# Linear-attention mixers of a two-layer block rebuilt: feature-major keys, queries and gates, batched chunk updates and scores

## Chip, cores and metric

One core of a Trainium2 chip runs the whole program. The metric is the device time of one execution in microseconds (us).

## What is computed

A first block of two layers (256 tokens, width 1024, all f32), then a second block of two layers. Each layer of the first block runs four mixers on one projection of 14 parts, 3088 columns wide: a short convolution, a spatial gate and two gated linear attentions (GLA with 4 heads of 32 keys, HGRN2 with 4 heads of 64 keys, values 64 wide). The change is in the last two, which run this in chunks of 16 tokens:

```python
b = jnp.cumsum(log_a, axis=2)                      # within a chunk
scores = einsum('bnihk,bnjhk->bnhij', q * exp(b - b_ref), k * exp(b_ref - b))
o_intra = einsum('bnhij,bnjhv->bnihv', where(causal, scores, 0), v)
k_upd, decay = k * exp(b_last - b), exp(b_last[:, :, 0])
new_state = d[..., None] * state + einsum('bjhk,bjhv->bhkv', kc, vc)   # scan over 16 chunks
o_inter = einsum('bnihk,nbhkv->bnihv', q * exp(b), s_prev)
o = rms_norm(o_intra + o_inter, norm_g) * silu(r)  # norm over the 64 values of a head
```

The four mixers' outputs are joined, multiplied by `w_out`, gated and added to x. Layer 0 then has a dense feed-forward part, layer 1 a mixture of 8 experts. The second block (forgetting attention, sparse attention, feed-forward parts) is left as it is.

## The kernel before

The five engines have one instruction stream each, written out by hand, and meet through semaphores. SyncE (SP) streams all big weights in order, in sets of 128x3072 f32 (1.5 MB), through a ring of 7 slots; a set is sent for when the one 7 places ahead has been freed. In layer 0's mixers the eight sets of the input projection (IN) alternate with eight sets of the modulation weights (ADA), which VectorE (DVE) adds up (`modulation(0)` to `(7)`, `ada_add`, L1307 to L1316).

TensorE (PE) takes PSUM banks 0 to 3 in turn (`take`, L476); it waits until the unit four back was emptied, and before the change only DVE empties them (`full`, `out_of`). Banks 4 to 7 hold the output product (`out_product`, L664), half hh of token tile t in bank 4 + 2t + hh.

The mixers of a layer (PE L547 to L662, DVE L1340 to L1526, ACT L2229 to L2249) run like this. PE: low-rank gate (L552); 14 feature blocks of 128x256 (L565) from sets 0 to 4, the rest token-major, as 128 or 384 columns (L540); the gate sums (L530) and `w_gate` (L577) after set 0, the spatial product (L589) after set 6; six transposes of the keys (L598); then, for each token tile and block of keys, the state updates (L609), one matmul of 512 columns (8 chunks x 64 values) for each head, over a copy of the values that DVE masks by chunk (L1471) in two buffers; between these, k = 0 to 3 of the output product (L668); column sums of the modulation (L523) and gate sums (L530). DVE moves the updates to `st3` (L1459) and runs the scan over chunks, 15 steps of 3 (L1481). PE waits for it (`state_ready`, L627). Then for each token tile and head: scores (L641), the product of state and queries for all chunks (L652), masked scores times values (L636). DVE copies the scores through a causal mask (L1503), keeps of the 8 x 64 columns those of each token's own chunk (L1507), sums them (L1509) and adds the two parts (L1497). At the end DVE norms 128x1024 token-major (L1515 to L1525), PE turns the result (L500), DVE moves it (L1304), and k = 4 to 7 of the output product follow.

In the second block, L1107 is the scores of the compressed keys, L1169 the values of sparse attention; their rows serve only as prices. A matmul of f32 stands in the records as two weight loads (PEld) and two matmuls (PE), so "x48" is 24 matmuls.

Of the kernel before, what the change touches and what calls it, by code (L numbers as in the profile page):

```python
# [22 lines left out]
P = 128  # L23
T = 256
# [23 lines left out]
K3, Q3, CB, CC, CX, SU = 0, 3, 6, 8, 10, 12  # L48
FMB = 14
SV, V8, R8 = 0, 256, 768  # L50
TMW = 1280
# [3 lines left out]
_ORDER = [6, 11, 5, 10, 0, 1, 2, 3, 4, 7, 12, 9, 13]  # L55


def _columns():
    at, out = 0, {}
    for name, n in [  # L60
# [4 lines left out]
        ("w2c", 2 * 2 * HD), ("pe", 2 * 16), ("w_gate", 2 * P), ("a_bf", 1),  # L65
# [7 lines left out]
def _rows():  # L73
    at, out = 0, {}
    for name, n in [("og", 2 * 512), ("qk_g", 2 * HD), ("kc_g", HD), ("ks_g", HD), ("kw_g", HD),
                    ("bq_g", HD), ("b_bg", 48), ("inv", 8)]:
        out[name] = (at, n)
        at += n
    return out, at
# [86 lines left out]
def program(nc, ins, out):  # L166
    ctx = ExitStack()
    with ctx:
# [35 lines left out]
        sct = sb("sct", [P, 2, P])  # L204
# [40 lines left out]
        warm = stat(1)  # L245
        assert at_st[0] <= 512
# [8 lines left out]
        o8f = proj[:, CB * T:(CB + 4) * T]  # L255
        o8 = o8f.rearrange("p (a n) -> p a n", a=NT)
        vm = proj[:, CX * T:(CX + 4) * T].rearrange("p (a n) -> p a n", a=2)
        picked = scr[:, 0:NCH * HD]
# [10 lines left out]
        dec = yacc_b[:, 1536:1536 + 48].rearrange("p (b c) -> p b c", b=3)  # L269
        zc = yacc_b[:, 0:512].rearrange("p (b t) -> p b t", b=2)  # L270
        oc = yacc_b[:, 512:1024].rearrange("p (b t) -> p b t", b=2)
# [67 lines left out]
        first_unit = []  # L339

# [80 lines left out]
        def _(pool):  # L421
# [33 lines left out]
            g.count_on(pool.memset(sct[:, :, :], 0.0), "consts")  # L455
            for l in range(DEPTH):
# [3 lines left out]
                                            base=0, pattern=[[0, 4], [1, P]], channel_multiplier=-1), "ws_ready")  # L460

# [10 lines left out]
        def _(pe):  # L472
# [3 lines left out]
            def take():  # L476
# [6 lines left out]
            def filled(ins):  # L483
                ins.then_inc(sems("filled"), 1)

            def release(ins, n):

                ins.then_inc(sems(f"free{n % NSLOT}"), 1)

            def all_out():  # L490

                pe.wait_ge(sems("evacuated"), g.units)
# [11 lines left out]
            def norm_t(src=x, by=diag):  # L504

                first_unit.append(g.units)
                for t in range(NT):
                    g.wait("xn_ready")
                    for u in range(KD // 2):
                        b = take()  # L510
# [36 lines left out]
            def mixers(l):  # L547
# [7 lines left out]
                low_rank = g.units  # L555

                for s, n in enumerate(at["in", l]):
                    landed(pe, n)
                    w = slot(n).rearrange("p (k n) -> p k n", k=KD)
                    for blk in range(3):  # L560
                        fb = 3 * s + blk
                        if fb < FMB:
                            b = take()
                            for k in range(KD):
                                last = mm(b[:, 0:T], w[:, k, blk * P:(blk + 1) * P], h_t[:, k, :],  # L565
                                          start=(k == 0), stop=(k == KD - 1))
                            if blk == 2:
                                release(last, n)
                            else:
                                filled(last)  # L570
                    if 3 * s + 2 >= FMB:
                        tok_product(n, 2 * P if s == 4 else 0, P if s == 4 else COLS)
                    if s == 0:

                        b = take()
                        pe.wait_ge(sems("evacuated"), low_rank)
                        filled(mm(b[:, 0:T], col("w_gate", l * P, P)[0:16, :], gl, start=True, stop=True))  # L577

                        gate_sums(mod_sum[0] if l else adac)
                    if s == 6:  # L580
# [12 lines left out]

                g.wait("ku_ready")
                for t in range(NT):
                    b = take()
# [1984 lines left out]
```

## Time and profile before

| | us |
|---|---|
| median of 3 runs | 2618.18 (2616.41 to 2618.45) |
| the profiled execution | 2616.07 |
| its span in the trace | 2614.5 |
| PE busy | 2438.5 (93% of the span) |
| DVE busy | 786.4 (30%) |
| ACT busy | 307.0 (12%) |

The span runs from the first to the last instruction; 1.6 us of the execution lie around it. A view of stretches (windows) gives, for a part of the span, the busy time of each engine with the instructions in brackets, then PEclk, the mean clock that TensorE was granted (1.00 is 2.4 GHz, 0.50 is 1.2 GHz), and the DMA engines' share and rate. Matmuls overlap, so a group's "mean ns of one" is the length of one record and not its price; the price is busy time by count.

### The profile page before, as it was taken

How to read it: one execution, taken by the hardware profiler on the slowest of the kernel's cores; microseconds unless marked ns; L12 is line 12 of the kernel's file. 1: busy time of each engine (PE TensorE's matmuls, PEld its weight loads, DVE VectorE, ACT ScalarE, POOL GpSimd, SP SyncE). 2: the span in 40 equal slices, each digit the busy share in tenths (PEclk: the TensorE clock that was granted, in tenths of full speed). 3: DMA queues.
4: the chain of work that ended last, by engine and by line, in shares of the span. 5: the costliest groups of instructions: out<-in, count | busy, mean ns of one | idle time of the engine just before them, and what ended most of it. 6: DMA issues, size and time to landing. Idle time of an engine off the chain costs nothing.

```text
span 2614.5 us, 30114 instructions
## 1 busy us (share of the span) xinstructions
PE 2438.5 (93%) x12442; PEld 1679.6 (64%) x12442; DVE 786.4 (30%) x1665; ACT 307.0 (12%) x801; POOL 6.1 (0%) x31
## 2 busy tenths in 40 slices
PE   3988999998879999999999999989899999779999
PEld 2734677783466667667666666655757775546776
DVE  5576223435630001001100111034621213681212
ACT  1200100110010000000000000020211112151111
POOL 0000000000000000000000000000000000000000
PEclk9995999999589999999999999999899999799999
DMA  9730457720059997998899889953124343303440
GB/s 407 282 147 0 159 219 309 300 97 0 0 224 389 383 385 300 381 384 360 326 381 381 335 354 380 380 240 142 49 91 151 145 161 128 121 1 121 145 161 24
DMA packets 55404, 584.70 MB, mean 224 GB/s; under 512 B 6256, under 2 KB 6512, under 8 KB 8432
## 3 DMA queue, kind: packets, MB, share of 16 engines
q1 hardware_dynamic: 53424, 577.73, 55.7%
q10 hardware_dynamic: 1856, 5.21, 0.5%
q8 instruction: 92, 1.51, 0.2%
q14 instruction: 32, 0.26, 0.0%
HBM read 581.86 MB, written 1.05 MB: 223 GB/s over the span
## 4 chain that ended last, share of the span: by engine, by line
PE 88%; DVE 9%; issue 1%; ACT 1%; DMA 1%; SPq 0%; DVEq 0%; ACTq 0%
PE bank L694 18%; PE bank L812 16%; PE bank L708 8%; PE bank L823 8%; PE bank L839 8%; PE bank L540 7%; PE bank L668 4%; PE bank L856 4%; PE bank L565 4%; PE bank L652 2%; PE bank L513 1%; PE bank L801 1%; PE bank L641 1%; PE bank L879 1%; PE bank L609 1%
## 5 line engine op out<-in xcount | busy, mean ns | idle before, releaser
L694 PE MATMUL bank<-h_t,ring 128*128 128x256 f32 x2112 | 470.9, 382 | 2.2 <-DVE h_t L1278 1.4
L694 PEld LDWEIGHTS bank<-h_t,ring 128*128 128x128 f32 x2112 | 404.9, 192 | 83.5 <-issue 28.6
L812 PEld LDWEIGHTS bank<-scr,ring 128*128 128x128 f32 x3584 | 409.0, 192 | 63.6 <-issue 63.6
L812 PE MATMUL bank<-scr,ring 128*128 128x128 f32 x3584 | 424.0, 277 | 2.3 <-issue 2.3
L1702 DVE TENSOR_TENSOR scr<-bank,scr 128x128 f32<-128x128 f32 x168 | 49.0, 291 | 763.8 <-ACT scr L2282 763.8
L708 PE MATMUL bank<-ring,proj 128*128 128x512 f32 x528 | 237.4, 593 | 0.5 <-DVE proj L1564 0.4
L823 PE MATMUL bank<-ring,scr 128*128 128x512 f32 x448 | 216.2, 605 | 0.0
L839 PE MATMUL bank<-ring,scr 128*64 128x256 f32 x1792 | 205.8, 382 | 0.0
L839 PEld LDWEIGHTS bank<-ring,scr 128*64 128x64 f32 x1792 | 123.7, 137 | 99.0 <-issue 42.4
L1556 DVE SCALAR_TENSOR_TENSOR proj<-bank,cols,proj 128x254 f32<-128x254 f32 (+1 forms) x176 | 76.8, 478 | 349.3 <-ACT proj L2261 344.7
L540 PE MATMUL bank<-ring,h_t 128*128 128x384 f32 (+1 forms) x576 | 167.4, 452 | 0.2 <-DVE scr L1830 0.2
L708 PEld LDWEIGHTS bank<-ring,proj 128*128 128x128 f32 x528 | 100.3, 190 | 100.4 <-issue 94.8
L2282 ACT ACTIVATE scr<-bank 128x128 f32<-128x128 f32 x168 | 46.5, 277 | 883.5 <-PE bank L812 600.4
L540 PEld LDWEIGHTS bank<-ring,h_t 128*128 128x128 f32 x576 | 101.6, 191 | 63.0 <-issue 1.6
L823 PEld LDWEIGHTS bank<-ring,scr 128*128 128x128 f32 x448 | 76.5, 190 | 73.9 <-issue 73.9
L668 PE MATMUL bank<-ring,ym_t 128*128 128x512 f32 x256 | 117.2, 615 | 4.2 <-DVE ym_t L1304 3.4
L856 PE MATMUL bank<-ring,scr 128*64 128x512 f32 x448 | 108.5, 605 | 0.0
L565 PE MATMUL bank<-h_t,ring 128*128 128x256 f32 x448 | 97.6, 380 | 0.0
L668 PEld LDWEIGHTS bank<-ring,ym_t 128*128 128x128 f32 x256 | 49.5, 197 | 70.7 <-issue 65.2
L565 PEld LDWEIGHTS bank<-h_t,ring 128*128 128x128 f32 x448 | 85.1, 190 | 13.0 <-issue 1.8
L2261 ACT ACTIVATE proj<-bank,cols 128x256 f32<-128x256 f32 x88 | 44.8, 559 | 317.7 <-PE bank L694 317.7
L1314 DVE SCALAR_TENSOR_TENSOR scr<-ring,st,scr 128x3072 f32 (+1 forms) x21 | 71.7, 3412 | 0.2
(414 smaller groups left out, 1687.8 us busy)
## 6 DMA issues: line engine op xcount, KB each, us to landing
ring<-in_stream SPq DMA_DIRECT2D x366, 1536.0 KB, 8.1
gate<-in_b_ada ACTq DMA_DIRECT2D x3, 512.0 KB, 10.0
x<-in_x ACTq DMA_DIRECT2D x1, 1024.0 KB, 11.8
out<-x SPq DMA_DIRECT2D x4, 256.0 KB, 2.0
cols<-in_cols SPq DMA_DIRECT2D x1, 963.5 KB, 6.1
rows<-in_rows ACTq DMA_DIRECT2D x1, 732.0 KB, 13.2
ws<-in_sgu_w ACTq DMA_DIRECT2D x2, 256.0 KB, 7.7
proj<-in_b_ada ACTq DMA_DIRECT2D x1, 512.0 KB, 5.1
```

The costliest lines, as they stand in the source:

```text
L540: last = mm(b[:, 0:width], h[:, k, t * P:(t + 1) * P], w[:, k, lo:lo + width], start=(k == 0), stop=(k == KD - 1))
L565: last = mm(b[:, 0:T], w[:, k, blk * P:(blk + 1) * P], h_t[:, k, :], start=(k == 0), stop=(k == KD - 1))
L652: filled(mm(b[:, c0 * HD:NCH * HD], la[rs, blk, t * P:(t + 1) * P], st3[rs, blk, t * NCH + c0 - 1:(t + 1) * NCH - 1, :], start=True, stop= ...
L668: last = mm(bank[4 + 2 * t + hh][:, :], ym_t[:, k, t * P:(t + 1) * P], slot(n)[:, k % 3 * D + hh * 512:k % 3 * D + (hh + 1) * 512], start= ...
L694: last = mm(b[:, u * T:(u + 1) * T], w[:, u, k, :], h_t[:, k, :], start=(k == 0), stop=(k == KD - 1))
L708: last = mm(bank[4 + 2 * t + hh][:, :], actb[:, j % 4, t * P:(t + 1) * P], slot(n)[:, 2 * KD * P + hh * 512:2 * KD * P + (hh + 1) * 512], ...
L812: last = mm(bank[i][:, u * CAP:(u + 1) * CAP], w[:, u, k, :], hg[:, k, 0:CAP], start=(k == 0), stop=(k == KD - 1))
L823: last = mm(bank[4 + hh][:, :], act_h[:, i, :], slot(n)[:, 2 * KD * P + hh * 512:2 * KD * P + (hh + 1) * 512], start=(q == 0 and i == 0), ...
L839: last = mm(bank[2][i * CAP_L:(i + 1) * CAP_L, 0:2 * P].rearrange("p (u f) -> p u f", u=2), hg[:, k, CAP:GCOL], w[i][:, :, k, :], start=(k ...
L856: last = mm(bank[6 + hh][i * CAP_L:(i + 1) * CAP_L, :], turned_l[:, i * CAP_L:(i + 1) * CAP_L], slot(n)[:, 2 * KD * P + hh * 512:2 * KD * ...
L1314: i = v.scalar_tensor_tensor(out=dst, in0=slot(n), scalar=c1, in1=dst, op0=ALU.mult, op1=ALU.add)
L1556: v.scalar_tensor_tensor(out=buf[:, j % 4, d:T], in0=bk[:, u * T:(u + 1) * T - d], scalar=wk, in1=buf[:, j % 4, d:T], op0=ALU.mult, op1=AL ...
```

## The change

Projected columns are put in another order: keys and queries (sets 0 and 1), then all token-major columns (sets 2 and 3), then the convolution's, the spatial gate's and the output gates' (r, g) blocks, 18 feature blocks in all. ScalarE (ACT) empties the feature blocks (with a sigmoid or silu on the way), DVE the token-major units. Keys are turned after set 3. State updates use rows of 32 tokens (2 chunks): ACT writes two copies of the values with one chunk of each pair zeroed (`vm2`), and 64 matmuls of 128 columns go to banks 4 to 7, two token tiles one behind the other; DVE and ACT each empty two banks. All 16 score matmuls run after set 5 into the same banks; DVE masks them with 4 instructions into `sct`, which POOL has zeroed. After set 7 the output is summed in PSUM feature-major (`heads_out`): 16 matmuls of masked scores, 120 matmuls of 16 columns with the state as weights. The norm is ACT squares, one matmul with a block-of-ones matrix for each bank, ACT root, DVE reciprocal. Both halves of the output product follow; the turn of the output is gone. `sct` and `o8` in proj are gone, and the norm after the experts takes `diag_u`.

The diff's core (8 blanks taken off at the left; what stands as removed elsewhere is in the functions above):

```diff
-K3, Q3, CB, CC, CX, SU = 0, 3, 6, 8, 10, 12
-FMB = 14
-SV, V8, R8 = 0, 256, 768
-TMW = 1280
+K3, Q3, CC, CX, CB, SU, R8 = 0, 3, 6, 8, 10, 12, 14
+FMB = 18
+SV, V8 = 0, 256
+TMW = 768
 _SIZES = [256, 256, 256, 256, 256, 128, 128, 256, 16, 256, 256, 256, 256, 256]
 _STARTS = [sum(_SIZES[:i]) for i in range(len(_SIZES))]
-_ORDER = [6, 11, 5, 10, 0, 1, 2, 3, 4, 7, 12, 9, 13]
+_ORDER = [6, 11, 5, 10, 4, 7, 12, 1, 2, 0, 3, 9, 13]
...
+zc = zf.rearrange("p (b t) -> p b t", b=2)
+oc = proj[:, 512:1024].rearrange("p (b t) -> p b t", b=2)
+vm2 = ym_all[:, 0:4 * 512].rearrange("p (a h c v) -> p a h c v", a=NT, h=8, v=HD)
+sct = yacc_b.rearrange("p (b n) -> p b n", b=4)
+osq = scr[:, m0 + 1536:m0 + 2560].rearrange("p (j n) -> p j n", j=2)
+orc = scr[:, m0:m0 + 1024].rearrange("p (j n) -> p j n", j=2)
+diag_u = proj[:, D:D + 2 * P].rearrange("p (a n) -> p a n", a=NT)
...
+        pool.wait_ge(sems("u_full"), 2 * (l + 1))
+        g.count_on(pool.memset(yacc_b, 0.0), "sct_zero")
...
+    def take(who="dve"):
         if g.units >= 4:
-            pe.wait_ge(sems("evacuated"), g.units - 3)
+            event, n = evac_at[g.units - 4]
+            pe.wait_ge(sems(event), n)
+        made[who] += 1
+        evac_at.append(("evacuated" if who == "dve" else "evacuated_act", made[who]))
+        units_of[who].append(g.units)
+        g.units += 1
...
+        def feature_block(n, fb, blk):
+            b = take("act")
+            block_unit[l, fb] = g.units - 1
+            w = slot(n).rearrange("p (k n) -> p k n", k=KD)
+            for k in range(KD):
+                last = mm(b[:, 0:T], w[:, k, blk * P:(blk + 1) * P], h_t[:, k, :],
+                          start=(k == 0), stop=(k == KD - 1))
+            if blk == 2:
+                release(last, n)
+            else:
+                filled(last)
...
+            event, n = evac_at[keys_turned[0]]
+            pe.wait_ge(sems(event), n)
+            pe.wait_ge(sems("vm_ready"), 4 * (l + 1))
+            for t in range(NT):
+                if t:
+                    pe.wait_ge(sems("u_out_dve"), 4 * l + 2)
+                    pe.wait_ge(sems("u_out_act"), 4 * l + 2)
+                for blk in range(3):
+                    hs, kd = heads(blk)
+                    for i, h in enumerate(hs):
+                        for r in range(4):
+                            rs = slice(32 * r, 32 * r + 32)
+                            last = mm(bank[4 + r][i * kd:(i + 1) * kd, blk * P:(blk + 1) * P],
+                                      kut[rs, t, blk * P + i * kd:blk * P + (i + 1) * kd],
+                                      vm2[rs, t, h, :, :], start=True, stop=True)
+                last.then_inc(sems("u_full"), 1)
+        def chunk_scores():
+            g.wait("qs_ready")
+            pe.wait_ge(sems("u_out_dve"), 4 * l + 4)
+            pe.wait_ge(sems("u_out_act"), 4 * l + 4)
+            for h in range(8):
+                blk, i, kd = head_at(h)
+                rs = slice(i * kd, (i + 1) * kd)
+                for t in range(NT):
+                    ts_ = slice(t * P, (t + 1) * P)
+                    c = t * T + h // 4 * P
+                    last = mm(bank[4 + h % 4][:, c:c + P], ks[rs, blk, ts_], qs[rs, blk, ts_],
+                              start=True, stop=True)
+            last.then_inc(sems("scores8"), 1)
+        def heads_out():
+            pe.wait_ge(sems("sct_ready"), 4 * (l + 1))
+            g.wait("qe_ready")
+            g.wait("state_ready")
+            def place(h, lo, n):
+                c = h // 4 * T + lo
+                return bank[6 + h % 4 // 2][h % 2 * HD:(h % 2 + 1) * HD, c:c + n]
+            for t in range(NT):
+                for hs in (range(0, 4), range(4, 8)):
+                    for h in hs:
+                        c = t * T + h // 4 * P
+                        mm(place(h, t * P, P), pt[:, t, V8 + h * HD:V8 + (h + 1) * HD], sct[:, h % 4, c:c + P],
+                           start=True, stop=False)
+                    for c in range(max(1, t * NCH), (t + 1) * NCH):
+                        for h in hs:
+                            blk, i, kd = head_at(h)
+                            rs = slice(i * kd, (i + 1) * kd)
+                            last = mm(place(h, c * CH, CH), st3[rs, blk, c - 1, :],
+                                      la[rs, blk, c * CH:(c + 1) * CH],
+                                      start=False, stop=(c == (t + 1) * NCH - 1))
+            last.then_inc(sems("o_full"), 1)
...
+            if s in (2, 3):
+                tok_product(n, 0, COLS)
+            else:
+                for blk in range(3):
+                    feature_block(n, 3 * (s if s < 2 else s - 2) + blk, blk)
+                    if s == 0 and blk == 0:
+                        b = take()
+                        pe.wait_ge(sems(low_rank[0]), low_rank[1])
+                        filled(mm(b[:, 0:T], col("w_gate", l * P, P)[0:16, :], gl, start=True, stop=True))
...
+            elif s == 3:
+                turn_keys()
+                keys_turned[0] = g.units - 1
+            elif s == 4:
+                chunk_updates()
+            elif s == 5:
+                chunk_scores()
+            elif s == 6:
...
+        heads_out()
...
+        for j in range(2):
+            pe.wait_ge(sems("sq_ready"), 2 * l + j + 1)
+            b = take("act")
+            root_unit[l, j] = g.units - 1
+            filled(mm(b[:, :], bones[:, :], osq[:, j, :], start=True, stop=True))
+        g.wait("half_ready")
+        out_product(at["out", l], range(KD // 2), lambda: pe.wait_ge(sems("heads_read"), 2 * (l + 1)))
         g.wait("o8_ready")
-        to_features(lambda t, k: o8[:, t, k * P:(k + 1) * P], 4)
-        all_out()
         out_product(at["out", l], range(KD // 2, KD))
...
+        if before_second is not None:
+            before_second()
...
+        def have(*blocks_):
+            for fb in blocks_:
+                by_act(block_unit[l, fb])
...
         g.done(v.tensor_scalar(qs[:, 0, :], la[:, 0, :], 0.0, None, ALU.min), "z_ready")
-        gate_out(l, 0, bias_next if l else gate)
         modulation(0)
-        projected(1)
-        g.done(v.tensor_scalar(pf[:, Q3, :], pf[:, Q3, :], 32.0 ** -0.5, None, ALU.mult))
-        g.wait("sig_ready")
...
+        have(K3 + 1, K3 + 2)
         for j in range(2):
             g.done(v.tensor_scalar(pf[:, K3 + 1 + j, :], pf[:, K3 + 1 + j, :], oml_l[l][:, j:j + 1],
                                    lb_l[l][:, j:j + 1], ALU.mult, ALU.add), "f_ready" if j else None)
+        gate_out(l, 0, bias_next if l else gate)
...
-        projected(3)
+        have(Q3 + 2)
         g.wait("exp_ready")
         g.done(v.tensor_tensor(qs, pf[:, Q3:Q3 + 3, :], qs, ALU.mult))
         g.done(v.tensor_tensor(ks, pf[:, K3:K3 + 3, :], ks, ALU.mult), "qs_ready")
-        modulation(3)
-        projected(4)
         g.wait("exp2_ready")
         g.done(v.tensor_tensor(pf[:, K3:K3 + 3, :], pf[:, K3:K3 + 3, :], la, ALU.mult), "ku_ready")
+        tokens_out(0)
         g.done(v.tensor_tensor(la, pf[:, Q3:Q3 + 3, :], bsum, ALU.mult), "qe_ready")
-        modulation(4)
-        projected(5)
+        modulation(3)
         for t in range(NT):
             g.done(v.bn_stats(bnst[:, 6 * t:6 * t + 6], pt[:, t, SV:SV + GW]))
...
             g.done(v.tensor_scalar(pt[:, t, SV:SV + GW], pt[:, t, SV:SV + GW], mv[:, 2 * t:2 * t + 1],
                                    rstd[:, t:t + 1], ALU.subtract, ALU.mult),
                    "sv_ready" if t == NT - 1 else None)
+        tokens_out(1)
+        g.done(v.tensor_copy(pev, ones1), "v8_ready")
+        for t in range(NT):
+            out_of(v.tensor_copy(kut[:, t, :], full()[:, 0:384]))
+        modulation(4)
...
+        for t in range(NT):
+            dve.wait_ge(sems("u_full"), 2 * l + t + 1)
+            for r in range(2):
+                g.done(v.tensor_copy(st3[:, :, t * NCH + 2 * r:t * NCH + 2 * r + 2, :],
+                                     bank[4 + r][:, 0:384].rearrange("p (b c v) -> p b c v", b=3, v=HD)),
+                       "u_out_dve")
+        dve.wait_ge(sems("u_out_act"), 4 * (l + 1))
...
+        g.wait("sct_zero")
+        dve.wait_ge(sems("scores8"), l + 1)
+        for b in range(4):
+            g.done(v.copy_predicated(sct[:, b, :].rearrange("p (n i) -> p n i", n=4),
+                                     okm[:, :].unsqueeze(1).to_broadcast([P, 4, P]),
+                                     bank[4 + b][:, :].rearrange("p (n i) -> p n i", n=4)), "sct_ready")
         modulation(5)
-        projected(6)
...
+        have(CX + 1)
...
+        have(CB + 1)
         g.done(v.tensor_tensor(ym_t[:, 0:2, :], pf[:, CB:CB + 2, :], oc, ALU.mult))
+        modulation(6)
...
+        have(SU + 1)
         g.done(v.tensor_tensor(ym_t[:, 2:4, :], pf[:, SU:SU + 2, :], oc, ALU.mult), "half_ready")
-        modulation(6)
-        projected(7)
-        g.done(v.tensor_copy(pev, ones1), "r_in")
         modulation(7)
-        for t in range(NT):
-            out_of(v.tensor_copy(kut[:, t, :], full()[:, 0:384]))
...
+        for j in range(4):
+            have(R8 + j)
+            g.done(v.tensor_scalar(pf[:, R8 + j, :], pf[:, R8 + j, :], col("og", 2 * l + j // 2, 1), None,
+                                   ALU.mult))
         columns_out(l, 1)
         gate_out(l, 1, gate)
...
+        for j in range(2):
+            by_act(root_unit[l, j])
+            g.done(v.reciprocal(orc[:, j, :], orc[:, j, :]))
+            g.done(v.tensor_tensor(osq[:, j, :], bank[6 + j][:, :], orc[:, j, :], ALU.mult), "heads_read")
+            g.done(v.tensor_tensor(ym_t[:, 4 + j:8:2, :], osq[:, j, :].rearrange("p (n t) -> p n t", n=2),
+                                   pf[:, R8 + j:R8 + 4:2, :], ALU.mult), "o8_ready" if j else None)
...
+        block_out(K3)
...
+        g.done(a(ks[:, 0, :], ks[:, 0, :], ACT.Ln, bias=ones1), "zl_ready")
+        block_out(K3 + 1, ACT.Sigmoid)
+        block_out(K3 + 2, ACT.Sigmoid)
         g.wait("f_ready")
         g.done(a(la[:, 1:3, :], pf[:, K3 + 1:K3 + 3, :], ACT.Ln), "la_ready")
+        block_out(Q3, scale=32.0 ** -0.5)
+        block_out(Q3 + 1)
+        block_out(Q3 + 2)
...
+        g.wait("v8_ready")
+        for t in range(NT):
+            for c in range(2):
+                a(vm2[:, t, :, c, :], pt[:, t, V8:V8 + 512].rearrange("p (h v) -> p h v", v=HD), ACT.Copy,
+                  scale=parity[:, c:c + 1]).then_inc(sems("vm_ready"), 1)
+        for fb in (CC, CC + 1, CX):
+            block_out(fb)
+        for t in range(NT):
+            act.wait_ge(sems("u_full"), 2 * l + t + 1)
+            for r in (2, 3):
+                a(st3[:, :, t * NCH + 2 * r:t * NCH + 2 * r + 2, :],
+                  bank[4 + r][:, 0:384].rearrange("p (b c v) -> p b c v", b=3, v=HD), ACT.Copy
+                  ).then_inc(sems("u_out_act"), 1)
+        for fb in (CX + 1, CB, CB + 1, SU, SU + 1):
+            block_out(fb)
+        for j in range(4):
+            block_out(R8 + j, ACT.Silu)
         g.done(a(warm, ones1, ACT.Sqrt))
-        root(P, 16)
+        act.wait_ge(sems("o_full"), l + 1)
+        for j in range(2):
+            a(osq[:, j, :], bank[6 + j][:, :], ACT.Square).then_inc(sems("sq_ready"), 1)
+        for j in range(2):
+            a(orc[:, j, :], full()[:, :], ACT.Sqrt, bias=epsc, scale=1.0 / HD
+              ).then_inc(sems("evacuated_act"), 1)
```

## Rows read from the trace of the kernel before

**Rows 1.** The page: busy tenths and granted clock in 40 slices, chain by engine.
```profile
PE   3988999998879999999999999989899999779999
...
DVE  5576223435630001001100111034621213681212
...
PEclk9995999999589999999999999999899999799999
...
PE 88%; DVE 9%; issue 1%; ACT 1%; DMA 1%; SPq 0%; DVEq 0%; ACTq 0%
```

**Rows 2.** Windows, layer 0's mixers: projections, updates, scan, heads, norm, output product.
```profile
56.50:147.20 90.70, 90.64 (x394) 68.10 (x395) 52.20 (x71) 14.16 (x17) 0.63 (x1) 1.00 0.74 281
147.20:182.70 35.50, 27.94 (x69) 8.33 (x67) 19.61 (x26) 3.83 (x4) 0.00 (x0) 0.90 0.44 175
182.70:194.50 11.80, 7.09 (x37) 4.55 (x37) 11.02 (x47) 0.00 (x0) 0.00 (x0) 0.81 0.00 0
194.50:241.10 46.60, 46.55 (x95) 22.41 (x95) 34.14 (x65) 0.00 (x0) 0.00 (x0) 0.50 0.00 1
241.10:253.40 12.30, 2.56 (x11) 1.97 (x11) 10.01 (x13) 0.42 (x2) 0.00 (x0) 0.50 0.00 0
253.40:269.90 16.50, 16.50 (x34) 7.25 (x35) 4.76 (x10) 2.37 (x7) 0.00 (x0) 0.85 0.07 10
```

**Rows 3.** Windows, layer 1's mixers: the sum of the same six stretches.
```profile
sum 207.00, PE 186.71 PEld 111.62 DVE 106.65 ACT 20.77 POOL 0.00; mean PE 31.12 PEld 18.60 DVE 17.77 ACT 3.46 POOL 0.00
```

**Rows 4.** Timeline of PE: start, length, line, shapes (weights, moving), count.
```profile
60.12 10.63 PE L565 MATMUL bank<-h_t,ring 128*128 128x256 f32 x48
...
135.42 1.09 PE L589 MATMUL bank<-ws,proj 128*64 128x128 f32 x16
...
163.55 3.70 PE L668 MATMUL bank<-ring,ym_t 128*128 128x512 f32 x8
...
182.70 3.73 PE L523 MATMUL bank<-ones,scr 128*128 128x1 f32 x32
...
2276.99 7.01 PE L1107 MATMUL bank<-scr 64*128 64x15 f32 x64 [0.85 <-DVE scr L2037]
```

**Rows 5.** Windows, the stretch of L1107, and groups of PE at both clocks.
```profile
2277.00:2283.80 6.80, 6.80 (x64) 6.80 (x66) 0.00 (x0) 0.00 (x0) 0.00 (x0) 0.50 0.00 0
...
L523 PE MATMUL bank<-ones,proj 128*128 128x1 f32 x32 | 7.0, 352 | 43.1 <-DVE proj L1314 43.1
...
L1169 PE MATMUL bank<-proj,scr 128*64 128x128 f32 x192 | 13.2, 273 | 0.0
...
L530 PE MATMUL bank<-proj,ones 128*128 128x512 f32 x4 | 2.0, 619 | 0.0
```

**Rows 6.** Chain in order of time: start, length, engine, line, count.
```profile
196.81 0.66 PE bank L636 x2
197.47 0.72 PE bank L641 x2
...
253.38 16.42 PE bank L668 x32
```

**Rows 7.** Groups of DVE, ACT and POOL, forms kept apart.
```profile
L1481 DVE SCALAR_TENSOR_TENSOR scr<-scr,yacc 128x64 f32<-128x64 f32 x45 | 10.2, 281 | 0.5
...
L1357 DVE COPY proj<-bank 128x384 f32<-128x384 f32 x6 | 3.3, 554 | 6.3 <-PE bank L540 6.3
...
L1338 DVE TENSOR_TENSOR gate<-bank,gate 128x512 f32<-128x512 f32 x4 | 2.8, 692 | 0.5 <-PE bank L530 0.3
...
L2237 ACT ACTIVATE scr<-proj 128x512 f32<-128x512 f32 x1 | 0.6, 630 | 0.0
...
L450 POOL MEMSET rmask<- 128x256 f32 x1 | 0.3, 312 | 0.1
...
L1247 DVE RECIPROCAL st<-st 128x1 f32<-128x1 f32 x14 | 2.3, 164 | 8.9 <-ACT st L2190 8.9
...
L1240 DVE RECIPROCAL st<-st 128x32 f32<-128x32 f32 x3 | 1.1, 353 | 3.8 <-ACT st L2190 3.8
```

More of the change, by code:

```diff
@@ L557, in mixers @@
+                keys_turned = [0]
                 for s, n in enumerate(at["in", l]):
                     landed(pe, n)
[L559 to L570, printed above, removed]
@@ L1051, in shared_kv @@
                                   start=(i == 0), stop=(i == 15))
[L1052 removed]
+                        if tile in (11, 23):
+                            last.then_inc(sems(f"free{n % NSLOT}"), 1)
+                        elif tile == 31:
                             release(last, n)
@@ L1522, in mixers @@
-                for t in range(NT):
-                    g.done(v.tensor_tensor(o8[:, t, :], o8[:, t, :], row("og", l * 512, 512), ALU.mult))
-                g.wait("r_ready")
-                g.done(v.tensor_tensor(o8, o8, pt[:, :, R8:R8 + 512], ALU.mult), "o8_ready")
-                features_out(4, 4)
+                for j in range(2):
[4 more added lines that the diff above has]
+                                           pf[:, R8 + j:R8 + 4:2, :], ALU.mult), "o8_ready" if j else None)
@@ L2138, in _ @@
             g.done(v.memset(lb_l[0], 0.0))
+            for j in range(2):
+                g.done(v.tensor_reduce(parity[:, j:j + 1], cmask[:, j:NCH:2], AX, ALU.add),
+                       "parity_ready" if j else None)
             for l in range(DEPTH):
@@ L2229, in mixers, with full, block_out @@
             def mixers(l):
+                def full():
+                    u = units_of["act"][g.units]
+                    g.units += 1
+                    event, count = filled_at[u]
+                    act.wait_ge(sems(event), count)
+                    return bank[u % 4]
+                def block_out(fb, func=ACT.Copy, scale=1.0):
+                    a(pf[:, fb, :], full()[:, 0:T], func, scale=scale).then_inc(sems("evacuated_act"), 1)
+                block_out(K3)
                 g.wait("z_ready")
@@ L2529, in _small @@
     put("a_bf", i["a_b_f_2"].T)
+    put("og", np.stack([np.tile(i[name][l], 2) for l in range(DEPTH) for name in ("gla_norm_g", "hgrn_norm_g")], 1))
     r = np.zeros((P, NROW), np.float32)
@@ L2536, in put_row @@
         r[:, a0:a0 + n] = a.reshape(1, n)
-    put_row("og", np.concatenate([np.concatenate([np.tile(i["gla_norm_g"][l], 4), np.tile(i["hgrn_norm_g"][l], 4)])
-                                  for l in range(DEPTH)]))
     put_row("qk_g", np.concatenate([i["a_q_gain_2"][0], i["a_k_gain_2"][0]]))
```

246 lines of the change are left out of this document (76 added, 170 removed).

## The prediction

> **What bounds the kernel now.** I read the page first [rows 1]: TensorE carries 88% of the chain that ended last, and where its digits dip VectorE's rise. Two dips are the mixers of the first block: slices 3 and 4 (196 to 327 us) for layer 0 and 9 to 11 for layer 1. The granted clock dips with them. Then the windows of layer 0's mixers by stage [rows 2]: what to see is which stages hold PE at work at 1.00 and which do not. The projections are 90.7 us with PE busy throughout at full clock. The next 122.7 us (56.5+90.7 = 147.2 to 269.9) hold far less matrix work: 35.5 us of updates with 7.6 us idle, a scan of 11.8 us of which DVE is busy 11.0, 46.6 us of per-head products at half clock, a norm of 12.3 us with PE busy 2.6, and 16.5 us of output product. Layer 1 is the same shape, 207.0 us in all [rows 3] against 213.4. After these stages PE is never short of weights for long, so what a mixer gets shorter by, the kernel gets shorter by; the feed-forward part starts from a full ring either way.
>
> **Projections, about 0.** The columns are the same, 3072 of them. A set of three feature blocks is 10.6 us (48 records) [rows 4]; the 18 blocks and 4 token-major units of 384 columns cost what 14 blocks and the old units cost. I keep 90.7 us [rows 2], which holds the transposes, gate sums and spatial product too. This holds only if ACT empties the blocks in time: one block comes every 3.5 us, and ACT needs about 0.5 us for it (512 columns are 0.63 us [rows 7]) plus a table load for sigmoid and silu. DVE loses 14 copies, so it has room.
>
> **Waits that are moved.** Layer 0 starts at 56.5; sets 4 to 7 are four times 10.6, so PE ends set 3 at 56.5 + 90.7 - 42.4, about 105, turns the keys and reaches the updates one set later, at about 116. DVE has 52.2 busy us in the old stage of 90.7 [rows 2]; of these it now owes about two thirds by the end of set 3, in 48.5 us, so it can empty set 3 as it comes, and `ku_ready` is there 10 us before. The values are out at about 106 (behind them on DVE: the key copies and `modulation(4)`), and ACT's four copies of 512 columns at 0.63 us [rows 7] end at 108.5: 8 us to spare. If that cover goes, PE and set 5 behind it wait for each us. The scan (45 instructions, 10.7 us with its gaps [rows 7]) now lies under set 5 and is done at about 138, wanted at 164. POOL's zeroing of 2048 columns, at some 0.9 ns a column from 256 columns in 0.312 us [rows 7], is 2 us under the scan; only `sct`'s masking is behind it. That masking, 4 instructions of 512 columns at some 0.8 us each, ends at about 145. `modulation(5)` to `(7)` end some 10 to 14 us later than before, the last at about 160, and the SP queue holds all later sets behind each. The DMA engines had nothing left to bring from 182.7 on [rows 2], so some 15 us later they are still done before 200, where the feed-forward part begins after 225. In layer 1 DVE has no modulation at all. So none of these costs anything; the cover is sets 4 to 7, 42 us.
>
> **Updates, 10.0 us a layer.** 64 matmuls, 128 records. Nearest in form are the spatial product's, 64 columns of weights and 128 moving: 16 records in 1.09 us, 0.068 each [rows 4], so 8.7 us; between the token tiles PE waits for two copies of 384 columns on DVE and ACT each, 0.55 us apiece [rows 7], some 1.3 us. Bounds: 0.04 (more row groups at work together) gives 6.4, 0.110 (L1107 [rows 4]) gives 15.4.
>
> **Scores, 4.0 us.** 32 records with 128 columns of weights; L1107 takes 0.110 each, even at 0.50 [rows 4, 5]. Bounds 3.5 and 7.0 (L523 at half clock, 0.219 [rows 5]).
>
> **Heads, 20.1 us.** This is the term that decides. 16 matmuls of values are 32 records at 0.068, 2.2 us. The 120 matmuls of 16 columns are 240 records. No row has 64 columns of weights and 16 moving. L1107 has 15 moving and 128 of weights, two row groups in turn, 7.01 us for 64, 0.110 each, all at clock 0.50 [rows 4, 5]; L1169 has 64 of weights, 128 moving, 13.2 us for 192, 0.069 each [rows 5]. With so few moving columns the weights should set the price, which puts it from half of L1107, 0.055 (13.2 us), to all of it, 0.110 (26.4 us). I take 0.068, L1169's and L589's, nearest in weights: 16.3 us. Eight changes between whole-height and part-height matmuls cost 0.2 each: L636 takes 0.66 for two records [rows 6] where two weight loads at half clock are 0.44 [rows 5]. That is 1.6.
>
> **Tail.** Column sums 3.7 us (32 records [rows 4]), gate sums 2.0 and the two ones-matmuls 2.0, each 4 records of 512 columns [rows 5]; then the whole output product, eight k at 3.7 less overlap [rows 4], 29.0 us. DVE's chain beside it: ACT's root of the first bank ends 7.3 us after the heads, then reciprocal, product, product, reciprocal, product. A reciprocal of 1 column is 0.164 us and of 32 columns 0.353 [rows 7], 6.1 ns a column, so 512 columns are 3.3 us. The second bank is read at 16.0 us after the heads; PE wants it at 7.7 + 7.3 = 15.0. I add 1.0 us of stall. `o8_ready` comes at 16.7, wanted at 23.
> The Trainium skill (VectorE: DVE Perf Modes, First, the fixed hardware budget) says that the reciprocal repeats its divide 8 times. An estimate by that page, 8 times the 1.08 ns a column that lies between L1357's 384 columns and L1338's 512, is 8.6 ns: 4.4 us for 512, 2.2 us more stall a layer, and a time of 2549 where I say 2545. I go by the rows' 6.1.
>
> **Clock, 12 us.** The old updates ran at 0.90 on average and the heads at 0.50 though PE was busy 46.55 of 46.6 us [rows 2]. So part-height work lets the clock fall. I give 3 us each for blocks run at half clock behind updates and scores, and 6 behind the heads: column sums are 7.0 at half clock for 3.7 [rows 4, 5], the four matmuls of 512 add 2.7. It came back within the next 16.42 us of full matmuls [rows 6]. Bounds 4 and 18.
>
> **Sum.** 90.7 + 10.0 + 4.0 + 20.1 + 3.7 + 2.0 + 2.0 + 29.0 + 1.0 + 12.0 = 174.5 us. Layer 0 gains 213.4 - 174.5 = 38.9, layer 1 207.0 - 174.5 = 32.5. From the profiled execution's 2616.07 that leaves 2544.7, say 2545 us. That execution lies 2.1 us under the median of the three runs, within their spread. POOL's and DVE's few extra instructions at the start (under 1 us) lie under the first weights' transfer. The rest of the kernel I hold unchanged.
>
> **Rivals.**
> - A, cheap: weights half as wide cost half, row groups overlap, the clock hardly falls. Updates 6.4, scores 3.5, heads 17.0, clock 4, no stall: 158.3 a layer, 104 us gained, 2512. For it: L1107 keeps 0.110 at half clock. Against it: the old heads at 0.50.
> - B, dear: the 16-column records cost L1107's 0.110 (heads 30.2), updates 12, scores 5, clock 15, stall 2: 191.6 a layer, 37 us gained, 2579. For it: a floor a record that does not look at width. Against it: L1169.
> - C, slower than before: the 16-column matmuls of `heads_out` do not overlap. Heads 0 and 1 read different rows and write the same bank 6, and in L1107 the two row groups write two banks. Then each record costs its whole length, 0.273 us (L1169) to 0.352 (L523 at half clock) [rows 5]: 65.5 to 84.5 us in place of 16.3, the layers 223.7 to 242.7, in all 27 to 65 us slower, 2643 to 2681. It decides from 0.217 us a record on, (210.2 - 158.2) / 240, where 210.2 is the mean of the two layers now and 158.2 the sum of 174.5 without the 16.3. Against it: L589 and L1169 are column groups in one bank and overlap.
> The Trainium skill (TensorEngine Tiling (Array Packing), Gotcha 1: PSUM Pressure) says that different row tiles cannot access one PSUM bank at the same time. That would be C's mechanism; no row here has two row groups in one bank.
> - D, the change does not do what it says: a new wait (ACT late with a block, `vm_ready`, `sct_ready`) puts back what the batches save, some 35 us a layer. The 8 and 19 us to spare above speak against it; then about 2610 to 2620.
>
> **Chances.** Forecast 0.60 (2525 to 2565), A 0.15, B 0.15, C 0.07, D 0.03. The range leaves out C, D and the far ends of A and B: 2508 to 2585. A measurement of this kernel can tell 0.2%, 5 us, from no change. Faster 0.91 (forecast, A, B and some of D), same 0.02 (the rest of D), slower 0.07 (C).
>
> **What would show it.** In the profile after: the projections without idle PE; no idle PE during the scan; a heads stage of some 20 us a layer, 240 records at about 0.07; reciprocals of 3.3 us; a gap under 2 us in front of the second token tile's output product; the mixers at 175 us each. A heads stage above 56 us a layer, or PE idle in front of updates or heads, would make the prediction wrong in sign or in cause; 2545 would be right for a wrong reason if the clock stayed up and the heads cost 30.

## The result and the profile after

The changed kernel takes 2498.26 us (median of 4 runs, 2495.40 to 2498.74) against 2617.3 us (4 runs, 2616.01 to 2618.45): a ratio of 0.9545, 95% interval 0.9531 to 0.9559. I had said 2545 us, in a range from 2508 to 2585. The time is 119 us shorter, not 72, and lies below the range, below rival A's 2512 too. In a comparison further down, one execution of each kernel took far longer than all others (4872 us of the changed one, 3249 us of the one before); the ratios leave both out.

The page of the changed kernel, the busy tenths and the clock that answer to [rows 1]:

```profile
PE   2999999998899999999999999998999999589999
...
DVE  5662133443200010001001110135522224662222
...
PEclk9989999998899999999999999988999999699999
```

TensorE's two dips of the mixers are gone, and in these slices the granted clock stands at 8 or 9 where it fell to 5. The stages of layer 0's mixers, as windows (busy time of PE, PEld, DVE, ACT, POOL, then granted clock, DMA share, GB/s), to be laid beside [rows 2]:

```profile
57.20:116.00 58.80, 58.73 (x245) 42.54 (x250) 33.89 (x42) 19.16 (x28) 0.63 (x1) 1.00 0.72 284
116.00:119.50 3.50, 2.25 (x130) 1.44 (x129) 1.11 (x2) 1.25 (x3) 0.00 (x0) 1.00 0.69 204
119.50:130.10 10.60, 10.60 (x56) 9.08 (x52) 9.91 (x41) 1.64 (x4) 1.81 (x1) 1.00 0.55 233
130.10:132.00 1.90, 1.90 (x34) 1.66 (x33) 1.36 (x7) 0.38 (x1) 0.00 (x0) 1.00 0.43 84
132.00:142.50 10.50, 10.50 (x50) 8.98 (x50) 9.99 (x13) 2.05 (x3) 0.00 (x0) 1.00 0.54 212
142.50:154.10 11.60, 11.60 (x67) 9.91 (x66) 9.66 (x9) 1.15 (x3) 0.00 (x0) 1.00 0.88 339
154.10:163.40 9.30, 8.23 (x274) 7.33 (x273) 0.35 (x1) 1.87 (x3) 0.00 (x0) 1.00 0.86 336
163.40:169.40 6.00, 6.00 (x36) 6.00 (x33) 0.00 (x0) 1.09 (x2) 0.00 (x0) 0.58 0.03 9
169.40:175.50 6.10, 6.10 (x10) 2.54 (x11) 1.90 (x5) 0.67 (x1) 0.00 (x0) 0.57 0.00 0
175.50:182.60 7.10, 7.02 (x17) 2.84 (x15) 6.88 (x4) 0.80 (x3) 0.00 (x0) 1.00 0.00 0
182.60:184.60 2.00, 0.01 (x1) 0.01 (x1) 1.93 (x3) 0.00 (x0) 0.00 (x0) 1.00 0.00 0
184.60:207.20 22.60, 22.60 (x50) 9.88 (x51) 5.42 (x10) 2.37 (x7) 0.00 (x0) 0.92 0.21 76
```

In order: projections to the turned keys and set 4; updates; set 5, under which DVE is busy 9.91 us with the scan; scores; sets 6 and 7; the heads; column sums; gate sums and ones-matmuls; first token tile's output product; a gap in which only DVE works; the rest. PE is idle 1.25 us between the update tiles, 1.07 within the heads, 2.07 in the gap. The same work on PE's timeline (start, length, line, shapes, count, idle before), L637 the updates, L654 the scores, L673 the values and L679 the states of the heads, L566 the column sums:

```profile
115.95 1.18 PE L637 MATMUL bank<-ym_t,yacc 32*32 32x128 f32 x64
118.38 1.18 PE L637 MATMUL bank<-ym_t,yacc 32*32 32x128 f32 x64 [1.25 <-DVE scr L1494]
...
130.05 1.94 PE L654 MATMUL bank<-scr 32*128 32x128 f32 x32
...
154.06 0.66 PE L673 MATMUL bank<-yacc,proj 128*64 128x128 f32 x8
154.64 1.00 PE L679 MATMUL bank<-scr 32*64 32x16 f32 x56
155.58 0.66 PE L673 MATMUL bank<-yacc,proj 128*64 128x128 f32 x8
156.16 1.81 PE L679 MATMUL bank<-scr 64*64 64x16 f32 x56
...
163.39 6.14 PE L566 MATMUL bank<-ones,scr 128*128 128x1 f32 x32
...
184.59 22.56 PE L741 MATMUL bank<-ring,ym_t 128*128 128x512 f32 x48 [2.07 <-DVE scr L1553]
```

Length by count gives the price of a record: 1.18/64 = 0.018 us in the updates (half of these records load 32 weight columns and half 64; a merged line shows only the first shape), 1.00/56 = 0.018 for heads 0 to 3 (32 rows each, four row groups in turn), 1.81/56 = 0.032 for heads 4 to 7 (64 rows, two groups in turn). I had priced 0.068 for all three. In layer 1 the same heads run partly at half clock:

```profile
558.20 1.91 PE L679 MATMUL bank<-scr 32*64 32x16 f32 x64
...
561.09 3.60 PE L679 MATMUL bank<-scr 64*64 64x16 f32 x64
564.62 6.98 PE L566 MATMUL bank<-ones,scr 128*128 128x1 f32 x32
```

Now 1.91/64 = 0.030 and 3.60/64 = 0.056. Summed as in the prediction, from the starts of the stages on the timelines:

| us in a layer | forecast | layer 0 | layer 1 |
|---|---|---|---|
| projections, turn, spatial | 90.7 | 91.4 | 91.4 |
| updates | 10.0 | 3.5 | 3.6 |
| scores | 4.0 | 1.9 | 1.9 |
| heads | 20.1 | 9.3 | 11.4 |
| sums and ones-matmuls | 7.7 + 6 for the clock | 12.1 | 13.3 |
| output product | 29.0 | 29.6 | 27.9 |
| stall on the reciprocals | 1.0 | 2.1 | 1.8 |
| half clock behind updates and scores | 6 | 0 | 0 |
| sum | 174.5 | 149.9 | 151.2 |

(The sums are those of the unrounded lengths.) Against 213.4 and 207.0 before that is 63.5 + 55.8 = 119.3 us. The profiled execution of the changed kernel is 2498.62, 117.5 under that of before, so the rest of the kernel is what it was, to 2 us.

### The profile page after: what moved, and what is told of

It reads as the page before. It is cut to its first block, busy times and chain, and to the rows that moved or that the text cites. A ratio compares the mean times of both kernels' runs of the same rounds, so it can differ in the third digit from the quotient of the medians.

```text
span 2496.8 us, 31026 instructions
## 1 busy us (share of the span) xinstructions
PE 2355.4 (94%) x13042; PEld 1664.4 (67%) x13042; DVE 687.3 (28%) x1473; ACT 330.2 (13%) x855; POOL 10.0 (0%) x36
## 4 chain that ended last, share of the span: by engine, by line
PE 89%; DVE 8%; ACT 1%; issue 1%; DMA 1%; SPq 0%; DVEq 0%; ACTq 0%
PE bank L769 18%; PE bank L887 17%; PE bank L783 9%; PE bank L898 8%; PE bank L914 8%; PE bank L583 7%; PE bank L605 5%; PE bank L931 4%; PE bank L741 4%; PE bank L556 1%; PE bank L566 1%; PE bank L876 1%; PE bank L954 1%; DMA ring<-in_stream 1%; DVE proj L1394 1%
## 5 line engine op out<-in xcount | busy, mean ns | idle before, releaser
L769 PE MATMUL bank<-h_t,ring 128*128 128x256 f32 x2112 | 468.1, 380 | 2.5 <-DVE h_t L1358 1.7
L769 PEld LDWEIGHTS bank<-h_t,ring 128*128 128x128 f32 x2112 | 402.2, 191 | 83.6 <-issue 28.7
L583 PE MATMUL bank<-ring,h_t 128*128 128x384 f32 (+1 forms) x448 | 139.1, 472 | 0.2 <-DVE scr L1859 0.2
L605 PE MATMUL bank<-h_t,ring 128*128 128x256 f32 x576 | 127.6, 381 | 0.0
L605 PEld LDWEIGHTS bank<-h_t,ring 128*128 128x128 f32 x576 | 108.5, 190 | 17.6 <-issue 3.2
L583 PEld LDWEIGHTS bank<-ring,h_t 128*128 128x128 f32 x448 | 82.3, 190 | 54.9 <-issue 1.2
```

The lines of the kernel that those rows point to most:

```text
L583: last = mm(b[:, 0:width], h[:, k, t * P:(t + 1) * P], w[:, k, lo:lo + width], start=(k == 0), stop=(k == KD - 1))
L769: last = mm(b[:, u * T:(u + 1) * T], w[:, u, k, :], h_t[:, k, :], start=(k == 0), stop=(k == KD - 1))
```

## The experiments

A row group is the stripe of 32 or 64 partitions from which a small matmul takes its weights and its moving columns; a column group is the stripe that it writes. Theory O, formed on these rows: a small matmul's price is set by how many row groups stand in turn in the order of issue. Rival F: a record with few rows and columns is cheap by itself. Each kernel below is the changed kernel with one edit, unless it says more.

**Heads one after the other.**

```diff
-                            for c in range(max(1, t * NCH), (t + 1) * NCH):
-                                for h in hs:
+                            for h in hs:
+                                for c in range(max(1, t * NCH), (t + 1) * NCH):
```

> The 120 matmuls of 16 columns go head by head, so neighbours read the same rows and write the same bank. Theory O (row groups at work together set the price, and alone a record costs its load of 64 weight columns, 0.053 us at full clock, 0.107 at half): the 240 records take 12.8 us or more a layer where layer 0 shows about 6.5 now, and the clock falls earlier; 2510 to 2530 us, if layer 1 does it at half clock. Rival F (a record of 16 columns and few rows is cheap by itself, 0.02 to 0.03, whatever its neighbours): within 4 us of 2498.

Measured: 2519.4 us, ratio to before 0.9626 (0.9607 to 0.9644), some 21 us over the changed kernel. PE's timeline of this kernel in layer 0, and its windows over the same two groups:

```profile
154.64 2.81 PE L679 MATMUL bank<-scr 32*64 32x16 f32 x56
...
164.24 5.80 PE L679 MATMUL bank<-scr 32*64 32x16 f32 x64
...
154.60:157.40 2.80, 2.80 (x61) 2.73 (x58) 0.35 (x1) 1.45 (x2) 0.00 (x0) 1.00 0.68 237
164.20:170.00 5.80, 5.80 (x68) 5.72 (x66) 0.00 (x0) 0.00 (x0) 0.00 (x0) 0.50 0.00 0
```

The same 56 records take 2.81 us instead of 1.00, 0.050 each for 0.018, at the same clock; at half clock 0.091 for 0.030 (layer 1 above). Only their order differs, so F falls. O fits, but this order changes more than the rows: neighbours now write the same bank and the same column group too. What speaks for the rows is in the changed kernel itself: heads 0 to 3 and heads 4 to 7 have weights 64 wide and 16 moving columns and write the same two banks and column groups in the same order. They differ in their rows alone, and cost 0.018 and 0.032. No run changes the bank alone. Even this order, at full clock, is cheaper than the 0.068 that I had priced.

**Order of updates and scores.**

```diff
-                        for blk in range(3):
-                            hs, kd = heads(blk)
-                            for i, h in enumerate(hs):
-                                for r in range(4):
+                        for r in range(4):
+                            for blk in range(3):
+                                hs, kd = heads(blk)
+                                for i, h in enumerate(hs):
...
-                    for h in range(8):
...
-                        for t in range(NT):
+                    for t in range(NT):
+                        for h in range(8):
```

> Updates with the row group in the outermost loop, scores with the token tile outermost (four row groups in turn instead of the same one twice). Theory O: an updates tile of 64 records goes from 1.14 to about 2.6 us, the scores' 32 records from 1.87 to about 1.0 us; in all about +4 us, 2502. Rival F: both stages keep their length, 2498.

Measured in one run: 2512.1 us, beside 2615.6 for the kernel before; 2502 was expected. PE's timeline, layer 0:

```profile
116.19 3.80 PE L637 MATMUL bank<-ym_t,yacc 32*32 32x128 f32 x64
121.24 6.58 PE L637 MATMUL bank<-ym_t,yacc 32*32 32x128 f32 x64 [1.25 <-DVE scr L1494]
127.75 12.13 PE L605 MATMUL bank<-h_t,ring 128*128 128x256 f32 x48
139.81 2.23 PE L654 MATMUL bank<-scr 32*128 32x128 f32 x32
```

And its windows over the two tiles of updates:

```profile
116.20:120.00 3.80, 3.79 (x65) 2.24 (x64) 0.00 (x0) 0.38 (x1) 0.00 (x0) 1.00 0.71 230
121.20:127.80 6.60, 6.56 (x65) 3.70 (x65) 0.00 (x0) 0.00 (x0) 0.00 (x0) 0.50 0.65 274
```

A tile of updates at full clock goes from 1.18 to 3.80 us, 0.059 a record where I had expected 0.041. Changing the column group from one matmul to the next helps far less than I thought: 0.059 is near the 0.068 of the spatial product, two column groups of whole height [rows 4]. The second tile ran at half clock, and so did part of set 5. So the updates behave as O says; but here too neighbours share the bank as well as the rows, which no run takes apart. For the scores O failed: four row groups in turn (two for heads 4 to 7, which are 64 rows high) took 2.23 us, not 1.0, against 1.94 for the order with each group twice, at 1.00 both times. Scores load 128 weight columns a record, and L1107's 0.110, which has the same width at half clock [rows 4, 5], is 0.055 at full; 0.061 and 0.070 lie near it in either order. That fits a price set by the width of the weights, on which the turn of the row groups buys nothing; it was argued from these rows and not tried. With the token tile outermost the matmuls change between 32 and 64 rows three times instead of once, which may be the 0.29 us more; it was not tried apart.

**Without the part across chunks.** The inner loop above and its matmul are taken out.

> The 120 matmuls of queries and states are left out (the output lacks the part that comes across chunks). The heads stage falls from 9.3 (layer 0) and 11.4 us (layer 1) to about 2.6. Theory C1 (those matmuls make the granted clock fall): the column sums then run at full clock, 3.7 us for 6.1 to 7.0, and the gate sums 1.7 for 3.6; in all -22 to -26 us, about 2474. Rival C2 (the one-column matmuls of the column sums bring it down by themselves): the sums stay at half clock for a part, -14 to -18 us, about 2482.

Measured: 2468.7 us, ratio 0.9439 (0.9417 to 0.9462), some 28 us under the changed kernel. PE's timeline in layer 0 and in layer 1, and the windows over the sums in both:

```profile
153.59 1.97 PE L673 MATMUL bank<-yacc,proj 128*64 128x128 f32 x32
155.48 3.73 PE L566 MATMUL bank<-ones,scr 128*128 128x1 f32 x32
159.08 2.84 PE L573 MATMUL bank<-scr,ones 128*128 128x512 f32 x4
...
543.92 3.73 PE L566 MATMUL bank<-ones,scr 128*128 128x1 f32 x32
547.51 1.96 PE L573 MATMUL bank<-scr,ones 128*128 128x512 f32 x4
...
155.50:159.10 3.60, 3.60 (x35) 3.60 (x33) 0.00 (x0) 1.18 (x3) 0.00 (x0) 1.00 0.90 382
159.10:161.70 2.60, 2.60 (x6) 1.10 (x6) 1.21 (x4) 0.00 (x0) 0.00 (x0) 0.68 0.99 421
...
547.50:549.30 1.80, 1.80 (x6) 0.86 (x6) 1.06 (x4) 0.00 (x0) 0.00 (x0) 1.00 0.00 0
```

The column sums are 3.73 us instead of 6.14 and 6.98, as C1 has it: the clock is at 1.00 through them. But in layer 0 it falls right behind them (0.68, and the gate sums take 2.84 for 1.96), as C2 has it; in layer 1 it doesn't. It can fall behind either kind of work, and the two theories were not alternatives.

**The scan without its cover.** `g.wait("state_ready")` goes from the head of `heads_out` to behind `chunk_updates()`.

> TensorE waits for the scan over chunks right behind the updates instead of ahead of the heads. Theory (the scan lies wholly under sets 5 to 7, and that is what its old 11.8 us turned into): +12 to 13 us a layer and up to 2 us of clock, 2522 to 2530. Rival (VectorE's work would have been late anyway, or other waits take it up): under +12 in all, below 2510.

Measured: 2521.0 us, ratio 0.9634 (0.9616 to 0.9652). PE's timeline, layer 0:

```profile
130.68 12.70 PE L605 MATMUL bank<-h_t,ring 128*128 128x256 f32 x48 [12.02 <-DVE scr L1500]
```

12.0 us of idle PE in each layer, and set 5 takes 12.70 us for 10.63 (13.49 in layer 1), since the clock fell in the wait: 0.61 over it, 0.83 over set 5. For both layers that is 29 us; the time rose by 23 to 26, a little less than the rows say. Some 25 of the 119 us are therefore the place of the updates, which puts the scan under set 5, and not their batching.

**The stall on the reciprocals, and the sums at half clock.** Four kernels on one chip, beside 2617.6 us for the kernel before. First the changed kernel itself:

> The changed kernel unaltered, as the measure for the three beside it: 2495 to 2500 us.

It took 2495.4 us, ratio 0.9540 (0.9527 to 0.9552). Then, in `out_product`, the wait by bank:

```diff
-                if before_second is not None:
-                    before_second()
                 for hh in range(2):
+                    if before_second is not None:
+                        before_second(hh)
...
-out_product(at["out", l], range(KD // 2), lambda: pe.wait_ge(sems("heads_read"), 2 * (l + 1)))
+out_product(at["out", l], range(KD // 2), lambda hh: pe.wait_ge(sems("heads_read"), 2 * l + hh + 1))
```

> The second token tile's output product waits for bank 6 to be read before its first half and for bank 7 before its second, instead of for both before the first. Theory (the gap of 2.1 and 1.8 us is the second reciprocal's chain, 3.35 us and two products): the gap goes, and the fall of the clock behind it in layer 0 too; 4 to 6 us less than the changed kernel beside it. Rival (the chain only comes due later, at o8_ready): no change beyond 1 us.

Measured: 2491.1 us, ratio 0.9516 (0.9503 to 0.9529), 4.3 us less. The whole output product of layer 0 is one piece now, with no gap in it:

```profile
175.83 27.63 PE L741 MATMUL bank<-ring,ym_t 128*128 128x512 f32 x64
```

The intervals of the two ratios overlap slightly; the gap that is gone from the trace (2.1 us in layer 0, 1.7 in layer 1 of the kernel run beside it) carries the verdict. With this, the sums go ahead of the heads:

```diff
-                heads_out()
                 if l == 0:
                     column_sums(at["ada", 0, 1][-1], mod_sum[1])
                 else:
                     column_sums(at["ffn", 0] + FIRST_GROUP + 2 * NSLOT - 1, mod_sum[1])
                 gate_sums(mod_sum[1])
+                heads_out()
```

> As e5_wait_by_bank, and the column and gate sums of the modulation stand ahead of the heads instead of behind. Theory M (they cost 12.1 us a layer only because the clock has fallen by then; ahead of the heads they are 3.7 and 2.0 plus 2.0): 3 us or more under e5_wait_by_bank, at 2486 to 2491. Rival N (as much work runs at half clock, only other work, the ones-matmuls and the output product): within 2 us of e5_wait_by_bank, or above it, since nothing then covers the squares and the first reciprocal.

Measured: 2482.0 us, ratio 0.9481 (0.9461 to 0.9500), 9.1 us under the kernel with the wait by bank and 13.4 under the changed kernel: the fastest whole version here. PE's timeline, layer 0:

```profile
153.95 3.63 PE L566 MATMUL bank<-ones,scr 128*128 128x1 f32 x32
157.44 3.66 PE L573 MATMUL bank<-scr,ones 128*128 128x512 f32 x4
...
167.10 2.04 PE L679 MATMUL bank<-scr 64*64 64x16 f32 x64
169.90 1.98 PE L731 MATMUL bank<-scr,bones 128*128 128x512 f32 x4 [0.76 <-ACT scr L2315]
171.72 27.63 PE L741 MATMUL bank<-ring,ym_t 128*128 128x512 f32 x64
```

And in layer 1, with the window over the heads:

```profile
561.91 3.78 PE L731 MATMUL bank<-scr,bones 128*128 128x512 f32 x4 [0.76 <-ACT scr L2315]
565.49 28.46 PE L741 MATMUL bank<-ring,ym_t 128*128 128x512 f32 x64
...
549.50:561.10 11.60, 11.60 (x273) 10.43 (x272) 0.69 (x1) 0.00 (x0) 0.00 (x0) 0.65 0.01 3
```

The time is what M forecast or better, but the rows bear M out only in part. The column sums fall to 3.6 us in both layers (6.5 and 7.0 with the wait by bank alone), as M says; the gate sums stay slow (3.66 and 3.33). The squares leave 0.76 us uncovered. From the start of heads or sums to the end of the output product, layer 0 is 4.2 us shorter than with the wait by bank alone, and 1.5 of these are a stand-still within the heads that this kernel doesn't have (see the last section). Layer 1 is only 1.1 us shorter: heads, ones-matmuls and output product run at half clock for longer, which is what N says. The other 3.8 of the 9.1 us lie outside the mixers. There two executions of one and the same changed kernel already differ: from the end of layer 0's mixers to the projections' end in layer 1, 346.2 us in one and 343.6 in the other. So the gain is measured; the rows show at most some 4 us of it as won back from the clock. Last, with the wait by bank, the ones-matmuls first (they are taken out behind the sums, and DVE takes the reciprocals ahead of the sums' results):

```diff
+                for j in range(2):
+                    pe.wait_ge(sems("sq_ready"), 2 * l + j + 1)
+                    b = take("act")
+                    root_unit[l, j] = g.units - 1
+                    filled(mm(b[:, :], bones[:, :], osq[:, j, :], start=True, stop=True))
                 if l == 0:
                     column_sums(at["ada", 0, 1][-1], mod_sum[1])
```

> As e5_wait_by_bank, and the ones-matmuls stand right behind the heads, the sums behind them; VectorE takes the reciprocals ahead of the modulation's columns and gates. The chain of reciprocals then starts 8 to 10 us earlier and is covered in any case; against it stand 0.6 us of idle TensorE a layer until the first square. Within 2 us of e5_wait_by_bank.

Measured: 2489.1 us, ratio 0.9514 (0.9501 to 0.9527), 2.0 us under the wait by bank, at the edge of what was expected and not clear of noise.

## Why the prediction was wrong

- **What bounds the kernel:** right. TensorE's idle and half-clock time in the mixers was what could be gained; the rest of the kernel stayed as it was to 2 us. One reading was off: in [rows 1] PE's digits dip for layer 0 in the third and fourth slice, which is 131 to 261 us, not 196 to 327.
- **Projections and moved waits:** right. 91.4 us for 90.7, PE never waits there for ACT, `vm_ready`, `sct_ready` or the scan; POOL's zeroing is 1.81 us for 2. The wait that DVE's and ACT's copies cause between the update tiles is 1.25 for 1.3. The cover I had named for the scan is real: without it the kernel is some 25 us slower. Rival D fell.
- **Updates, scores, heads:** here it failed, by 6.5, 2.1 and 10.8 us in layer 0. The step is the price of a record, 0.068 in updates and heads and 0.110 in the scores; it measured 0.018, 0.061 (1.94/32), and 0.018 to 0.032. In the heads the 240 records of states cost 5.9 us for 16.3. The values with the changes between whole and part height cost 2.3 for 3.8: the values alone take 1.9 in the run without the part across chunks, so the changes were some 0.4 for 1.6. The stand-still adds 1.1. I took L1169 and L589 as nearest because their weights are as wide. But they have 128 moving columns and whole height, so what they show is column groups in turn, with 128 moving columns. The row that was nearest in kind was L1107, two row groups in turn, and I used it without turning its clock: 0.110 at half clock [rows 4, 5] is 0.055 at full, and half the weight columns make 0.028, beside the 0.032 measured. Rival A halved it once, for the width, and so stopped at 2512. For the updates I let 0.04 be the lower bound with no row behind it; with four row groups in turn a record is 0.018.
- **Rival C, one bank:** heads 0 and 1 stand in two row groups and write bank 6 one after the other, at 0.018 a record. The Trainium skill (TensorEngine Tiling (Array Packing), Gotcha 1: PSUM Pressure) says different row tiles cannot access one bank at the same time. Here they write different partitions of it, and the price is that of the updates, whose four row groups write four banks; whether two of them write at the same moment the records don't tell, but no cost of it shows. Rival C fell, and its price with it: in the order head by head a record is 0.050, not 0.273, and still far under C's turning point of 0.217.
- **Clock:** half right. Nothing was lost behind updates and scores, whose 6 us were priced for a fall that did not come: the clock stood at 1.00 through both stages and set 5 behind them, while the updates in the other order, 3.80 + 6.58 us, did bring it down. Behind the heads it fell as foretold, 6.1 and 7.0 us of column sums for 3.7; sums and ones-matmuls together took 12.1 and 13.3 us for 7.7, and in layer 1 the heads themselves lost 2.1. The 0.92 over the last part of the output product in layer 0 stands behind the gap of 2 us and not behind the heads: between them PE ran 7.1 us at 1.00.
- **Reciprocal and stall:** 3.35 us for 512 columns, where the rows' slope said 3.3, as the groups of the changed kernel show (busy us of all four, mean ns of one):

```profile
L1552 DVE RECIPROCAL scr<-scr 128x512 f32<-128x512 f32 x4 | 13.4, 3352 | 3.5 <-ACT scr L2317 3.4
```

The estimate of 4.4 us by the Trainium skill (VectorE: DVE Perf Modes, First, the fixed hardware budget), which says that the divide is repeated 8 times, is nearly a third too high; the measured 3.35 decides. The stall is 2.1 and 1.8 us for 1.0, and the half clock is not the reason. In layer 1 of the run without the part across chunks the sums and ones-matmuls ran at 1.00, and the gap is the same:

```profile
560.13 20.87 PE L734 MATMUL bank<-ring,ym_t 128*128 128x512 f32 x48 [2.07 <-DVE scr L1546]
```

Three small terms make it, read in layer 0: DVE starts the first reciprocal 0.1 us behind the output product (175.62 and 175.49), where the forecast had it 0.4 ahead; its chain to the second bank's read takes 8.9 us for 8.7; the first half of the output product takes 7.0 for 7.3.

Together: -6.5, -2.1, -10.8, and -6 for the clock behind updates and scores, with small terms of +0.8 in all, make the 24.6 us by which layer 0 fell short of 174.5. Layer 1 fell short of it by 23.3. The range went wrong with the same step. Its low end stood on rival A, whose three small-matmul terms (6.4, 3.5 and 17.0) were each too high, and the clock term could not make up for it.

## What to carry to other kernels

Before you scale the row of a small matmul to another shape, bring it to the same clock: a row read at half clock was the nearest in kind here, and unturned it helped to make a gain of 119 us look like 72. Then ask how many row groups stand in turn in the order of issue, and how many weight columns a record loads. Write loops over small tiles with the row group innermost where the weights are narrow (32 or 64 columns here); in the heads the order alone was worth 21 us, though it changes the bank with the rows. When a stage is batched, look at what stands behind it in the stream: a wait split by bank and sums moved ahead of the heads gave 13 us more.

## What was not expected of the hardware

Four row groups in turn with weights of 32 and 64 columns and 128 moving columns take 0.018 us a record; the same matmuls with the column group turning faster than the row group take 0.059, both at 1.00. Heads with 16 moving columns that turn neither row group nor column group take 0.050. So turning the column group while row group and bank stay brings a record nowhere near the price that turning the row group does.

In layer 0 PE stands still 1.07 us within the heads, for no cause that the profile shows:

```profile
160.13 0.99 PE L679 MATMUL bank<-scr 64*64 64x16 f32 x26
162.18 1.28 PE L679 MATMUL bank<-scr 64*64 64x16 f32 x38 [1.07 <-issue]
```

It is there as well, 1.0 to 1.5 us long and behind the same 26 records, in another execution of the same kernel, with the scan uncovered, with the wait by bank and with the ones-matmuls first. It isn't there in layer 1, nor where the sums stand ahead, nor in layer 0 of the kernels with the heads or the updates in another order. In layer 0 the DMA engines are at work at that moment (0.86 over the stage), in layer 1 they are idle. But with the updates in another order they are at work too (1.03, then 0.54, over the second tile's heads at half clock), and nothing stands still, so the DMA engines' work alone doesn't bring it about. Whether PE waits for its own instructions stays open; no run was made for it.
